# Order of the memory product units, the FFN's entry, and the sample's 31-tap convolution in a two-layer hybrid decoder step

**Profile.** The page is one execution under the profiler, slowest core; times in us unless marked ns, Lnnn a source line. Parts: engine busy times, 40 slices in busy tenths (PEclk is TensorE's granted clock), DMA queues, the critical chain, the costliest instruction groups (busy, mean ns, idle before and its releaser), DMA issues.

```text
span 2904.4 us, 44351 instructions; the slowest of 8 cores (2882.1 to 2904.4 us)
## 1 busy us (share of the span) xinstructions
PE 2724.0 (94%) x17052; PEld 1314.8 (45%) x17052; DVE 1575.8 (54%) x1729; ACT 1006.6 (35%) x1597; POOL 651.8 (22%) x793
## 2 busy tenths in 40 slices
PE   7889997999999998999998999889999899988996
PEld 3445553444444444444444455434444444444443
DVE  3854344674265445698257444547734644458952
ACT  3432234443233114454134221444423421244531
POOL 2221110243011000167113210004410110003651
PEclk9999998999999999999999999999999999999998
DMA  9657744487787532545764665447758784343441
GB/s 198 142 119 139 128 96 109 85 144 160 157 171 156 99 80 61 112 70 113 165 176 82 140 132 112 100 95 124 138 131 174 147 175 72 79 110 67 73 89 62
DMA packets 110429, 347.14 MB, mean 120 GB/s; under 512 B 13520, under 2 KB 22224, under 8 KB 109200
## 3 DMA queue, kind: packets, MB, share of 16 engines
q0 software_dynamic: 66672, 242.51, 47.7%
q1 hardware_dynamic: 43552, 101.80, 11.0%
HBM read 513.85 MB, written 38.88 MB: 190 GB/s over the span
## 4 chain that ended last, share of the span: by engine, by line
PE 80%; DVE 9%; DMA 4%; issue 3%; ACT 2%; POOL 2%; DVEq 0%; SPq 0%; POOLq 0%; ACTq 0%
PE PS L343 52%; PE PS L843 10%; PE PS L675 5%; DVE WU L1305 2%; PE PS L724 2%; PE PS L350 2%; PE PS L345 2%; PE PS L658 1%; PE PS L358 1%; DVE HB L1275 1%; DVE RX L1302 1%; DMA o_yp<-MR 1%; DMA xv<-WU 1%; PE PS L776 1%; DMA RING<-xv 1%
## 5 line engine op out<-in xcount | busy, mean ns | idle before, releaser
L343 PE MATMUL PS<-HB,RING 128*128 128x512 bf16 x6432 | 1479.5, 382 | 44.3 <-DVE MR L1305 14.7
L343 PEld LDWEIGHTS PS<-HB,RING 128*128 128x128 bf16 x6432 | 525.5, 98 | 624.5 <-issue 64.6
L1735 POOL DMA_DIRECT2D RING<-wall x364 | 200.5, 554 | 1567.9 <-PE PS L345 444.5
L1302 DVE SCALAR_TENSOR_TENSOR WU<-PS,PP,WU 128x1023 f32<-128x1023 f32 x352 | 450.3, 1280 | 104.4 <-ACT HF L1196 85.9
L1305 DVE TENSOR_TENSOR WU<-PS,WU 128x1024 f32<-128x1024 f32 (+1 forms) x144 | 176.2, 1224 | 450.1 <-PE PS L343 229.2
L1305 DVE TENSOR_TENSOR RX<-RX,PS 128x512 f32<-128x512 f32 (+1 forms) x160 | 122.8, 792 | 367.8 <-PE PS L843 126.4
L843 PE MATMUL PS<-MR,RING 128*128 128x512 bf16 x1408 | 314.4, 379 | 3.3 <-POOL MR L1838 3.3
L1081 ACT ACTIVATE WU<-PS 128x1024 f32<-128x1024 f32 x128 | 131.1, 1024 | 510.5 <-PE PS L343 256.7
L1191 ACT ACTIVATE WU<-PS,PP 128x1024 f32<-128x1024 f32 x176 | 211.2, 1201 | 221.5 <-PE PS L343 83.6
L345 PE MATMUL PS<-HS,RING 128*128 128x64 bf16 x1472 | 284.9, 194 | 0.0
L343 PE MATMUL PS<-MR,RING 128*128 128x512 bf16 x1024 | 246.8, 379 | 0.0
(11 more groups left out here) (245 smaller groups left out, 2407.8 us busy)
## 6 DMA issues: line engine op xcount, KB each, us to landing
RING<-wall POOLq DMA_DIRECT2D x364, 512.0 KB, 7.4
RX<-WU SPq DMA_DIRECT2D x128, 131.5 KB, 13.0
RING<-ckT POOLq DMA_DIRECT2D x32, 512.0 KB, 8.0
RING<-cvN POOLq DMA_DIRECT2D x32, 512.0 KB, 8.2
RX<-xpT SPq DMA_DIRECT2D x16, 512.0 KB, 17.4
RING<-ms POOLq DMA_DIRECT2D x16, 512.0 KB, 3.7
RING<-xv POOLq DMA_DIRECT2D x16, 512.0 KB, 6.9
xmid<-RX SPq DMA_DIRECT2D x16, 512.0 KB, 6.9
```

The costliest lines, as they stand in the source:

```text
L343: ins = pe.matmul(ps[:, h, :], lhs(kc), rhs(kc)[:, hs(h)], start=(kc == 0), stop=(kc == nk - 1))
L1302: return dve.scalar_tensor_tensor(out=out, in0=in0, scalar=scalar, in1=in1, op0=op0, op1=op1)
L1735: pool.dma_start(out=RING[s][:, :], in_=src).then_inc(*E.up(f"w{s}", name, by=16))
```

**Old kernel.**

- median of 3 runs: 2905.1 us (2901.05 to 3391.7)
- profiled execution, its own time: 2905.94 us
- span of its slowest core (core 1): 2904.4 us
- spans of the eight cores: 2882.1 to 2904.4 us
- TensorE matmul busy: 2724.0 us (94%), 17052 instructions
- VectorE, ScalarE, GpSimd busy: 1575.8, 1006.6, 651.8 us
- granted TensorE clock, mean of core 1: 0.979
- chain of waits that ended last: PE 80%, DVE 9%, DMA 4%, issue 3%, ACT 2%, POOL 2%

**Task.**

```python
# per layer (DEPTH 2), for a prompt row of 2048 positions and a group of 16 samples of 4 positions
h = rmsnorm(x, g_mix)
a_val, a_gate, gb, gc, hb, uv, xd, gate_pre = split(h @ w_in)
a, new_a = causal_dwconv(a_val * sigmoid(a_gate), buf_a, conv_a_w, conv_a_b)    # width 31
y_a = silu(layernorm(a, ln_a_g, ln_a_b)) @ w_a_out
cb, new_b = causal_dwconv(gc * hb, buf_b, conv_b_w, conv_b_b)                   # width 3
y_b = (gb * cb) @ w_b_out
u, v = split(gelu(uv)); v = layernorm(v, ln_c_g, ln_c_b)
y_c = chunk_spatial_gate(u, v, w_s, b_s) @ w_c_out
pd, new_d = causal_multiscale_pool(xd, buf_d, past)
y_d = (grouped(pd, w_d_grp) * scale_d) @ w_d_out
g_a, g_b, g_c, g_d = split(sigmoid(gate_pre))
x = x + (g_a * y_a + g_b * y_b + g_c * y_c + g_d * y_d) @ w_mix_out
q = rmsnorm(x, g_xattn) @ w_q                                                   # 4 heads of 256
s = q . mem_k;  p = softmax(s * 256 ** -0.5);  o = p . mem_v                    # 256 memory tokens
x = x + o @ w_xo
up, new_f = causal_dwconv(rmsnorm(x, g_ffn) @ w_up, buf_f, ffn_conv_w, ffn_conv_b)  # width 3
fa, fb = split(up)
x = x + (silu(fa) * fb) @ w_down
# after the layers: y = rmsnorm(x, g_final); all new buffers, mem_k and mem_v are outputs too
```

**Modification.**

- The kv products move: units 0 and 1 are made in the first step of the gates, and the others one step earlier each. The stores of ms come one step later.
- The xw products (V times w_xo) are made before mx and not after it; ScalarE copies all of the first two units, and ScalarE and VectorE share the others.
- In the ring, xw comes before mx and q (second block: xw) after xv. The sample's q or xw projection is no longer one block of 64 matmuls among the scores: eight pieces follow the eight steps of the second half of xv.
- ScalarE copies the turned weights of block t - 3 before it takes the exponentials of block t.
- At the FFN's entry the first three products of the first half are made one after the other, with the norm's sum of the second half behind the first of them; VectorE's norm of the first half is spread between the last residual adds; the fourth product goes to banks 6 and 7.
- The sample's convolution: GpSimd adds 31 products to 16 and then to 8 columns, and VectorE sums 8.

```diff
+KVN = [(0, 1), (2,), (3,), (4,), (5,), (6,), (7,), ()]
...
-            add("kv", o)
+            for n in KVN[o]:
+                add("kv", n)
             if 1 <= o <= 4:
                 add("qt", o - 1)
         elif o < 2:
             vs(14 + o)
-    for k in ("mx", "xw", "ms", "q", "xv") if p == 0 else ("mx", "ms", "xw", "xv"):
+    for k in ("xw", "mx", "ms", "xv", "q") if p == 0 else ("mx", "ms", "xv", "xw"):
...
-        CTMP = [MRf[:, o:o + 1984].rearrange("p (n k) -> p n k", k=31) for o in (0, 0, 8192, 8192)]
+        CTMP = [MRf[:, o:o + 1984].rearrange("p (n k) -> p n k", k=31) for o in (0, 0, 0, 8192)]
...
+            def pair67(name, release):
+
+                claim(6, release)
+                claim(7, release)
+                place[name] = 6
+                return PS[:, 6:8, :]
...
-                def sample8(kind, src, name, release):
-                    fixed(6, (q, name), release)
-                    for o in range(8):
-                        ws = wt(kind, o // 2)
-                        ins = group(PS[:, 6, o * 64:(o + 1) * 64], lambda kc: tile(ws, (o % 2) * 8 + kc), src, 8)
-                    ins.then_inc(*E.up(P, name, 8))
+                def sample_chunk(kind, name, o, src, release):
+                    ws = wt(kind, o // 2)
+                    if o == 0:
+                        fixed(6, (q, name), release)
+                    ins = group(PS[:, 6, o * 64:(o + 1) * 64], lambda kc: tile(ws, (o % 2) * 8 + kc), src, 8)
+                    ins.then_inc(*E.up(P, name, o + 1))
+
+                if p == 0:
+
+                    w.wait_ge(*E.at(V, "kvc", 7))
+                    for i in range(4):
+                        xw = wt("xw", i)
+                        for j in range(4):
+                            ps = single((q, "xp", i, j), (V if i > 1 and j % 2 else A, "xp", i, j))
+                            for a in range(4):
+                                hm = (j % 2) * 4 + a
+                                for fc in range(2):
+                                    c = 2 * (hm // 2) + fc
+                                    ins = pe.matmul(ps[:, a * 128:(a + 1) * 128], VF[:, c, (hm % 2) * 128:(hm % 2 + 1) * 128], tile(xw, (j // 2) * 8 + c), start=(fc == 0), stop=(fc == 1))
+                            ins.then_inc(*E.up(P, "xp", i, j))
+                        free("xw", i)
...
                 scores(0)
-                if p == 1:
-                    ones_half(P, A, A, q, 2, 1)
+                ones_half(P, A, A, q, 2, 1)
...
                 for t in range(1, 8):
                     scores(t)
                     if t > 2:
                         turn(t - 3)
-                    if t == 4:
-                        if p == 0:
-                            w.wait_ge(*E.at(V, "hS", 2))
-                            sample8("q", hsm, "qS", (A, "qS"))
-                            for u in range(4):
...
                 for o in range(8):
                     proj1("xv", 1, o, PT, (V, "x", 1, o))
+
+                    if p == 0:
+                        w.wait_ge(*E.at(V, "hS", 2))
+                        sample_chunk("q", "qS", o, hsm, (A, "qS"))
+                    else:
+                        w.wait_ge(*E.at(A, "oS"))
+                        sample_chunk("xw", "xS", o, lambda kc: QS[:, kc * 64:(kc + 1) * 64], (V, "xS"))
                     if o % 2:
                         free("xv", o // 2)
+                        free("xw" if p else "q", o // 2)
                     if o == 2:
...
-                for kc in range(8):
-                    w.wait_ge(*E.at(V, "h", 3, 0, kc))
-                    for ps, ws, u, a in first:
+                for i, (ps, ws, u, a) in enumerate(first):
+                    for kc in range(8):
+                        w.wait_ge(*E.at(V, "h", 3, 0, kc))
                         pe.matmul(ps[:, 0, :], tile(ws, a * 8 + kc), HB[:, kc, 0:512], start=(kc == 0), stop=(kc == 7))
-                ones_half(P, A, A, q, 3, 1)
-                if p == 1:
-                    ones_sample(P, A, q, 3)
+                    if i == 0:
+                        ones_half(P, A, A, q, 3, 1)
+                        if p == 1:
+                            ones_sample(P, A, q, 3)
 
                 for part in (first[0:2], first[2:3]):
                     for kc in range(8):
...
-                            ride = p == 1 and u > 1
+                            ride = p == 1 and u > 2
                             out = sample_up(u, a) if ride else None
-                            both(pair((q, "up", u, a), (V, "f1", u, a)), lambda kc: tile(ws, a * 8 + kc), hb, 8, out, hsm).then_inc(*E.up(P, "up", u, a))
-                    if p == 1 and u == 1:
+
+                            ps = (pair67 if u == 1 else pair)((q, "up", u, a), (V, "f1", u, a))
+                            both(ps, lambda kc: tile(ws, a * 8 + kc), hb, 8, out, hsm).then_inc(*E.up(P, "up", u, a))
+                    if p == 1 and u == 2:
                         w.wait_ge(*E.at(V, "hS", 3))
-                        for u0 in range(2):
+                        for u0 in range(3):
                             for a in range(2):
                                 ins = group(sample_up(u0, a), lambda kc: tile(slot((q, "up", u0)), a * 8 + kc), hsm, 8)
                         ins.then_inc(*E.up(P, "upS0"))
                         free("up", 0)
+                        free("up", 1)
                     E.mark(P, "upS", u)
-                    if p == 0 or u > 0:
+                    if p == 0 or u > 1:
...
+                    if p == 0:
+                        w.wait_ge(*E.at(V, "cas", 2))
...
+                if p == 0:
+
+                    for i in range(4):
+                        w.wait_ge(*(E.at(f"d_xv{i % 2}", q, i - 2) if i > 1 else E.at(f"d_ms{i % 2}", q, i + 2)))
+                        for j in range(0, 4, 1 if i < 2 else 2):
+                            w.wait_ge(*E.at(P, "xp", i, j))
+                            act.copy(OUTU[i % 2][:, j * 512:(j + 1) * 512], bank("xp", i, j)).then_inc(*E.up(A, "xp", i, j))
...
+                factor(P, A, 2, 1, None, p == 0)
                 for t in range(8):
-                    weights(t)
                     if t > 2:
                         turned(t - 3)
-                    if t == 4 and p == 0:
-                        w.wait_ge(*E.at(P, "qS", 8))
-                        act.activation(QS[:, :], PS[:, 6, :], AF.Identity, scale=1.0 / 16).then_inc(*E.up(A, "qS"))
...
+                if p == 0:
+                    w.wait_ge(*E.at(P, "qS", 8))
+                    act.activation(QS[:, :], PS[:, 6, :], AF.Identity, scale=1.0 / 16).then_inc(*E.up(A, "qS"))
...
-                    dve.tensor_reduce(out=CAS[:, c, :], in_=CTMP[c], axis=AX.X, op=ALU.add).then_inc(*E.up(V, "cas", c))
+                    dve.tensor_reduce(out=CAS[:, c, :], in_=CTMP[c][:, :, 0:8], axis=AX.X, op=ALU.add).then_inc(*E.up(V, "cas", c))
...
-                    if p == 0 and c in (1, 3):
-                        sample_conv(c // 2)
+                    if p == 0 and c in (0, 1):
+                        sample_conv(c)
...
+                if p == 0:
+
+                    for i in (2, 3):
+                        w.wait_ge(*E.at(f"d_xv{i % 2}", q, i - 2))
+                        for j in (1, 3):
+                            w.wait_ge(*E.at(P, "xp", i, j))
+                            dve.tensor_copy(OUTU[i % 2][:, j * 512:(j + 1) * 512], bank("xp", i, j)).then_inc(*E.up(V, "xp", i, j))
...
+                largest(0)
+                norm(2, 1, range(4))
+                largest(1)
+                normalise(0)
+                norm(2, 1, range(4, 8))
...
-                norm(3, 0)
                 for o in range(4, 8):
                     residual("x", 1, o)
+                    norm(3, 0, range(2 * o - 8, 2 * o - 6))
+                if p == 1:
+                    w.wait_ge(*E.at(P, "xS", 8))
+                    tt(XS[:, :, :].rearrange("p c n -> p (c n)"), XS[:, :, :].rearrange("p c n -> p (c n)"), PS[:, 6, :], ALU.add).then_inc(*E.up(V, "xS"))
                 norm(3, 1)
...
-                    if c == 2:
+                    if c == 3:
 
                         w.wait_ge(*E.at(P, "sp", 3))
                     wv = ppc(l, "conv_a_w", c * 31, 31).unsqueeze(1)
                     for t in range(TS):
                         out = CTMP[c].rearrange("p (s t) k -> p s t k", t=TS)[:, :, t, :]
-                        pool.tensor_tensor(out=out, in0=USX[:, c, :, t:t + 31], in1=wv.broadcast_to([128, NS, 31]), op=ALU.mult).then_inc(*E.up(G, "ct", c))
+                        pool.tensor_tensor(out=out, in0=USX[:, c, :, t:t + 31], in1=wv.broadcast_to([128, NS, 31]), op=ALU.mult).then_inc(*E.up(G, "ct0", c))
+                    w.wait_ge(*E.at(G, "ct0", c))
+                    pool.tensor_tensor(out=CTMP[c][:, :, 0:15], in0=CTMP[c][:, :, 0:15], in1=CTMP[c][:, :, 16:31], op=ALU.add).then_inc(*E.up(G, "ct1", c))
+                    w.wait_ge(*E.at(G, "ct1", c))
```

(64 more changed lines are left out.)

**Predicted.** TensorE was taken as the bound, with matmuls filling 2724.0 of 2904.4 us. Terms 28 + 16 + 5 + 7 + 4 = 60 us, 54 kept as some waits only move, gave 2851 us, between 2828 and 2882.

**After the run.** The kernel now needs 0.82% less time.

The changed kernel takes 2880.5 us (median of its runs; before: 2905 us). The ratio is 0.9918, with a 95% interval of 0.9895 to 0.9941: about 24 us, or 0.8%, faster. The forecast was 54 us.

A forecast was written before the change was run, and what follows sets the result against it.

The forecast's parts named there:

- the load of xv: Ring before xv: placed right behind ms, xv takes slots freed during mx; 24.1 us wait nearly goes, 28 us with slow matmuls.
- at the FFN's entry: FFN's entry: waits for normed rows and first banks, 9.2 and 10.2 us, are covered by the new order; 16 us.
- copying turned weights before the exponentials: Among the scores: copying the turned weights before the next exponentials takes perhaps 5 of 8.1 us of waits.
- the xw products (which make xv) ahead of mx: Products ahead of mx keep their dependence on copies, lose two fillers, meet fewer loads, hide the merged rows' wait; 7 us.
- the shorter sum of the sample's convolution: Sample's convolution: VectorE's 2.21 us reduction falls to about a quarter; eight of them are mostly hidden, so 4 us.
- its way to a slower kernel: GpSimd's adds delay loads and VectorE, xp store wait grows; about 60 us return, near 2912 us; slower by over 2%: 0.03.
- covers both: FFN's entry: sixteen matmuls behind the norm's sum and one pair in banks 6 and 7 cover normed-row and bank waits.
- The wait for the last residual: FFN's entry: VectorE's eight norm pieces still pace the second half, and this wait stays.
- meet fewer loads: Products ahead of mx, whose copies the xv store holds up (11.6 us wait), meet fewer loads there; part of 7 us.

**Why the prediction was right in its direction and wrong in its size.**

The forecast had five terms: 28 us for the load of xv (the stored product V times w_xo), 16 us at the FFN's entry, 5 us for copying turned weights before the exponentials, 7 us for the xw products (which make xv) ahead of mx, the mixer output, and 4 us for the shorter sum of the sample's convolution. They add up to 60 us, of which 54 were kept. The gain is about 24 us. The time of 2880.5 us lies in the range given, 2828 to 2882 us, but only 1.5 us under its top, and less than half of the forecast change came.

**The main cause of the shortfall: the convolution costs 24 us and was booked as a gain of 4 us.** With the convolution alone put back as it was, the kernel took 2856 us and not 2880; so the rest of the change gains 48 us, and was put at 56. The step that failed looked only at the one operation that gets cheaper: VectorE's sum does fall from 2.21 to 0.69 us, a saving of 12 us of VectorE's time over eight sums. It left out what the adds do to GpSimd and, through it, to VectorE. The prediction had named GpSimd's adds holding up its loads and VectorE as its way to a slower kernel, but as an unlikely one, with no price in the sum. GpSimd's work on one chunk, seen on core 1 of the kernel after at the start of the first pass, is now products, then two adds of 3.06 and 1.40 us:

```profile
60.73 6.05 POOL L1802 TENSOR_TENSOR MR<-KVU,PP 128x496 f32<-128x496 f32 x4
66.92 3.06 POOL L1804 TENSOR_TENSOR MR<-MR 128x960 f32<-128x960 f32 x1
70.12 1.40 POOL L1806 TENSOR_TENSOR MR<-MR 128x512 f32<-128x512 f32 x1
```

That costs in two ways. First, VectorE's operations with both inputs in SBUF can be held up while GpSimd's operations run beside them. In the same microseconds VectorE multiplies 15 columns, which took it 0.16 us in the kernel before (first line) and now takes 2.22:

```profile
70.54 0.16 DVE L1305 TENSOR_TENSOR STS<-WU,INVC 128x15 f32<-128x15 f32 x1
...
67.78 2.22 DVE L1317 TENSOR_TENSOR STS<-WU,INVC 128x15 f32<-128x15 f32 x1
70.11 0.18 DVE L1317 TENSOR_TENSOR MR<-STS,WU 128x15 bf16<-128x15 f32 x1
```

It ends at 70.00 us, just as GpSimd's add does (66.92 + 3.06 = 69.98). ScalarE's copy and then TensorE wait behind it, TensorE 2.08 us where it waited 0.50 (the kernel before first):

```profile
78.19 3.61 PE L350 MATMUL PS<-RING,HB 128*128 128x512 bf16 x16 [0.50 <-ACT WU L960]
...
77.00 3.61 PE L361 MATMUL PS<-RING,HB 128*128 128x512 bf16 x16 [2.08 <-ACT WU L971]
```

This wait is 2.05 to 2.09 us on every core of three further kernels that have the adds, two with the sums in their new places and one with them in the old, and on die 0 of the kernel after. It is 0.49 to 0.50 us on every core of the kernel before and of the one with the convolution put back. So the adds cause it, not the place of the sums. Later a VectorE product of two SBUF tiles, which starts at 135.96 us, takes 5.16 us. GpSimd's timeline at that time, the second chunk's first add and then the third chunk:

```profile
130.11 2.25 POOL L1804 TENSOR_TENSOR MR<-MR 128x960 f32<-128x960 f32 x1
...
135.46 4.56 POOL L1802 TENSOR_TENSOR MR<-KVU,PP 128x496 f32<-128x496 f32 x4
140.16 3.06 POOL L1804 TENSOR_TENSOR MR<-MR 128x960 f32<-128x960 f32 x1
```

VectorE's product outlasts all four of GpSimd's, which end at 140.02 us, by 1.10 us, about what it takes alone (1.22 us); and GpSimd's next add takes 3.06 us, where the one at 130.11 us, with VectorE idle, took 2.25. Two products of the layer norm take 5.27 us where 2.35 is usual, while the one with an input from PSUM, at 159.04 us beside GpSimd's work, keeps its 1.23 us. The kernel before has such cases too, a product of 2.26 us beside GpSimd's products; the adds make more of them. The Trainium skill, "SBUF — State Buffer", section "Who interferes with whom", states that a VectorE instruction with two SBUF inputs contends with a GpSimd instruction that reads SBUF, while one with at most one SBUF input does not, outside the modes in which VectorE uses both of its ports. The trace agrees, by 2.22 against 0.16 us and by the unchanged 1.23 us.

Second, the chunk is later. GpSimd begins a chunk only when VectorE has summed the last one, in both kernels, and VectorE is now to take the second sum two channel blocks earlier than before. It waits 5.05 us there and has the sum at 133.97 us, hardly earlier than in the kernel before (134.64 us), and TensorE waits behind it (1.62 and 2.84 us for banks, then 5.11 us where it waited 3.50). With the adds kept but the buffers, waits and places of the sums as before, the kernel took 2871 us (two executions): about 15 us of the 24 belong to the adds and 9 to the early sums. No run tells, within the 15 us, the held-up operations from the longer chunks.

**The load of xv: right in mechanism and size.** The forecast said that xv, placed right behind ms, takes slots freed before the scores, and that 28 us come back with the slow matmuls. With only the ring order and the place of the sample's projection put back, the kernel took 29 us more, and TensorE waited 23.2 us for the load again (24.1 us before the change).

**The FFN's entry: right in the first blocks, wrong in the second.** It was to give 4 us in each of four passes. The first blocks gained 7.6 us each (337.2 to 322.0 us for both, from entry to down projection). The second lost 2.6 us each. The step that failed here is the claim that the new order of the products "covers both" waits, for the normed rows and for the banks: it asked only for these and not for the sample's groups. In the second blocks these need bank 6, so they were moved behind unit 2, and the slots of up 0 and 1 are freed only after them. In GpSimd's program the loads for those slots stand ahead of its first FFN product, and in the trace it starts nothing else in the 25.48 us before them (GpSimd's timeline, kernel after):

```profile
1197.27 1.07 POOL L1743 DMA_DIRECT2D RING<-wall  x2 [25.48 <-PE PS L361]
1198.33 2.38 POOL L1851 TENSOR_TENSOR MR<-WU 128x1024 bf16<-128x1024 f32 x1
```

ScalarE's line in the kernel after shows the result, a wait of 7.67 us for GpSimd's product:

```profile
1200.81 1.20 ACT L1203 ACTIVATE WU<-PS,PP 128x1024 f32<-128x1024 f32 x1 [7.67 <-POOL MR L1851]
```

VectorE idles 7.29 us behind that and TensorE then 3.33 us (4.85 in the last pass), and soon after each stop its pairs of matmuls take 1.04 us instead of 0.60 for a while. With the two products put ahead of the loads and nothing else changed, the kernel took 12 us less and the second blocks gained 3.4 us each on the kernel before. With that the entry would have given 22 us and not 16. The wait for the last residual, which the forecast left as it was, also fell, from 7.3 to 3.3 us over the four passes.

**The xw products ahead of mx: forecast 7 us, measured nothing or a small loss.** The prediction expected them to meet fewer loads. The two first blocks' stretch of mx and xw products together, up to the scores, took 98.9 us before and 102.0 us after, and 100.4 to 101.6 us in the four other kernels with the new place (medians; cores differ by 7 us or more). TensorE waits 12.9 us for the copies held by the xv stores on core 1 (it was 11.6), and on the cores of die 0 12.9 to 16.5 us where the cores took 7.1 to 12.2 before: the prediction's way to a slower kernel had this wait grow, for ScalarE's lone copies of the first two units, a cause that no run tests. In exchange the wait ahead of the first scores, 5.2 us on core 1, is gone. In the windows of core 1 the clock is 0.70 and 0.79, and the DMA engines are full in the first:

```profile
410.00:420.00 10.00, 2.57 (x29) 2.16 (x26) 2.58 (x4) 2.15 (x4) 1.06 (x2) 0.70 1.02 301
420.00:430.00 10.00, 9.79 (x37) 4.04 (x38) 0.00 (x0) 0.00 (x0) 0.00 (x0) 0.79 0.45 165
```

(columns: window, us, busy of PE, weight loads, VectorE, ScalarE, GpSimd, granted clock, DMA share, GB/s). Beside the stores and two weight loads, the ms loads fill them, which now take the slots of the xw units as these are freed, three of them issued between 406.9 and 410.9 us (issues from 400 to 425 us, with the median us to landing):

```profile
RING<-ms POOLq DMA_DIRECT2D x4, 512.0 KB, 10.8
xv<-WU SPq DMA_DIRECT2D x4, 512.0 KB, 7.8
RING<-wall POOLq DMA_DIRECT2D x2, 512.0 KB, 7.4
```

In the kernel before the DMA engines are as full at this place, mostly with weight loads (0.98 and 1.03 from 430 to 450 us), so the products met no fewer loads. The stop, 6.06 us before and 6.17 now in the first pass, has only moved from ahead of the scores to ahead of mx, with the slow matmuls behind it: mx's first 48 take 12.51 us instead of 10.52. That the loads are what delays the stores was read from the trace; no run removed them.

**Turned copies first: forecast 5 us, about right.** The wait for them fell from 8.1 to 2.1 us, and to 2.7 us with the ring order and the sample's projection of before. In that last kernel the stretch from scores to xv is still 1.4 us shorter in the first blocks and 7.5 us in the second than before the change, so the term may be somewhat too small. No run isolates it.

The terms as measured: 29 us for xv, 10 us at the FFN's entry, some 9 us or less for the turned copies and what else lies in that stretch, nothing to minus 3 us for the xw products, and minus 24 us for the convolution. They give 21 to 24 us; the gain is about 24. The terms of xv and the convolution come from runs that put them back, the others from the lengths of stretches.

**What to carry to other kernels.**

Moving work from VectorE to GpSimd can be paid for by VectorE too: count GpSimd's reads of SBUF against every VectorE operation with two SBUF inputs that runs at the same time, and ask which engine waits for the chunk. When a unit's slot is freed later, look at what stands behind the load in the queue that issues it, since GpSimd held back everything there, here the first product of the FFN. Ordering the ring so that a unit takes a slot freed before, and not after, the work that it follows was worth the whole wait and the slow matmuls behind it, 29 us for 24 us of waits.

**What the runs showed of the hardware.**

VectorE's hold-up beside GpSimd is not set by VectorE's own size: an operation on 15 columns took 2.22 us instead of 0.16 and ended within 0.02 us of GpSimd's add. Nor does it end with the GpSimd operation during which it began: the product of 5.16 us was held through four of them.

The clock also fell near stops shorter than those for xv. At the FFN's entry of the second blocks TensorE stopped for 2.00 us, made 48 matmuls of 64 columns, and then its pairs of matmuls, with one on the sample's columns behind each, started 0.91 us apart and not 0.46, which is the pace of the 1.2 GHz level and not of 2.4 GHz; it did so again two pairs behind the next stop, of 3.33 us. The windows, with the granted clock as the first of the last three numbers, 0.66 in both:

```profile
1195.00:1200.00 5.00, 5.00 (x60) 2.96 (x56) 0.00 (x0) 0.00 (x0) 2.73 (x3) 0.66 0.29 34
1205.00:1210.00 5.00, 5.00 (x22) 2.07 (x23) 4.69 (x6) 2.20 (x3) 0.00 (x0) 0.66 0.36 73
```
